# Two small copies on GpSimd moved ahead of the next names and gather in a mixture-of-experts loop

**Profiler page.** The page is one execution under the profiler, slowest core; times in us unless marked ns, Lnnn a source line. Parts: engine busy times, 40 slices in busy tenths (PEclk is TensorE's granted clock), DMA queues, the critical chain, the costliest instruction groups (busy, mean ns, idle before and its releaser), DMA issues.

```text
span 1229.3 us, 18223 instructions
## 1 busy us (share of the span) xinstructions
PE 1170.6 (95%) x6582; PEld 881.7 (72%) x6582; DVE 909.1 (74%) x905; ACT 744.4 (61%) x777; POOL 317.7 (26%) x276
## 2 busy tenths in 40 slices
PE   4999999999999999999798999999999999999994
PEld 3777777776788888788565777777777777777761
DVE  4366666656476578556697989898989989898966
ACT  6265656555452336323466777877787787778744
POOL 1000000000211110103145454445444534543420
PEclk9999999999899999999888999999999999999999
DMA  5210100000311031743499999999999999999978
GB/s 188 70 35 18 35 18 20 18 18 1 75 35 35 1 104 35 268 146 104 152 359 390 374 390 380 384 379 390 383 381 385 384 381 381 388 387 385 380 261 317
DMA packets 83202, 271.59 MB, mean 221 GB/s; under 512 B 15680, under 2 KB 45408, under 8 KB 58576
## 3 DMA queue, kind: packets, MB, share of 16 engines
q1 hardware_dynamic: 72656, 247.82, 54.2%
q0 software_dynamic: 9344, 18.89, 4.7%
q10 hardware_dynamic: 1152, 4.19, 0.8%
HBM read 253.47 MB, written 25.79 MB: 227 GB/s over the span
## 4 chain that ended last, share of the span: by engine, by line
PE 51%; DMA 4%; issue 2%; DVE 2%; POOL 1%; ACT 0%; POOLq 0%; SPq 0%; DVEq 0%
PE ps L2437 27%; PE ps L2464 14%; PE ps L2000 5%; PE ps L2420 2%; DMA x_g<-h_dram,who 2%; PE ps L2429 1%; DMA slots<-h 1%; PE ps L1948 1%; DMA w_high<-y_dram 1%; DMA slots<-gf 1%; PE ps L1928 0%; DMA lists<-slots 0%; POOL who L1428 0%; DMA y_dram<-y,where 0%; PE ps L1923 0%
## 5 line engine op out<-in xcount | busy, mean ns | idle before, releaser
L2437 PE MATMUL ps<-w_high,in_hi 128*96 128x512 f32 x512 | 204.5, 399 | 0.5 <-DVE in_lo L2323 0.5
L2437 PE MATMUL ps<-w_lower,in_hi 128*96 128x512 f32 x512 | 202.4, 395 | 0.0
L2437 PE MATMUL ps<-w_high,in_lo 128*96 128x512 f32 x512 | 202.1, 395 | 0.0
L1437 POOL DMA_INDIRECT x_g<-h_dram,who x32 | 162.0, 5063 | 41.1 <-POOL who L1428 28.3
L2347 DVE TENSOR_TENSOR d_lo<-cat,d_hi 128x2048 fp32r<-128x2048 f32 x64 | 146.3, 2287 | 28.6 <-ACT d_hi L2241 28.6
L2309 DVE TENSOR_TENSOR w_lower<-w_raw,w_high 128x2048 fp32r<-128x2048 f32 x64 | 146.3, 2286 | 23.1 <-ACT w_high L2212 22.4
L2314 DVE TENSOR_TENSOR w_lower<-w_raw,w_high 128x2048 fp32r<-128x2048 f32 x64 | 143.4, 2279 | 0.0
L2218 ACT ACTIVATE w_high<-w_raw 128x2048 fp32r<-128x2048 f32 x62 | 118.8, 1918 | 23.8 <-PE ps L2437 23.4
L2241 ACT ACTIVATE d_hi<-cat 128x2048 fp32r<-128x2048 f32 x64 | 122.2, 1911 | 3.0 <-PE ps L2464 2.7
L2212 ACT ACTIVATE w_high<-w_raw 128x2048 fp32r<-128x2048 f32 x62 | 118.4, 1909 | 5.9 <-DMA w_raw<-exp_w_gate 3.9
L519 DVE TENSOR_TENSOR_SCAN prod<-cat,own 128x256 f32<-128x256 f32 (+7 forms) x64 | 83.4, 1345 | 37.0 <-ACT cat L446 36.9
(11 more groups left out here) (348 smaller groups left out, 2355.0 us busy)
## 6 DMA issues: line engine op xcount, KB each, us to landing
w_raw<-exp_w_gate SPq DMA_DIRECT2D x64, 1024.0 KB, 8.1
w_raw<-exp_w_up SPq DMA_DIRECT2D x64, 1024.0 KB, 9.6
cat<-exp_w_down SPq DMA_DIRECT2D x64, 1024.0 KB, 8.8
w_raw<-w_in SPq DMA_DIRECT2D x21, 512.0 KB, 3.9
xt<-x SPq DMA_DIRECT2D x8, 512.0 KB, 6.6
w_raw<-w_out SPq DMA_DIRECT2D x8, 512.0 KB, 6.9
x_g<-x SPq DMA_DIRECT2D x8, 512.0 KB, 4.4
x_dram<-cat SPq DMA_DIRECT2D x8, 512.0 KB, 5.4
```

Source lines behind the costliest of these rows:

```text
L1437: pool.indirect_dma_start(x_g[0:CAP, j, :], None, k["h2_dram"][:, :], bass.IndirectOffsetOnAxis(ap=names, axis=0), bounds_check=T - 1, oob ...
L2437: mm = pe.matmul(out, x_[:, n // 3, :], w_[:, n // 3, :], start=(n == 0), stop=(n == 3 * KD - 1))
```

**Starting point.**

| what | value |
|---|---|
| time, median of 3 (lowest to highest) | 1230.89 us (1230.01 to 1230.93) |
| span of the profiled execution | 1229.3 us |
| TensorE busy | 1170.6 us, 95% of the span |
| VectorE, ScalarE, GpSimd busy | 909.1 us (74%), 744.4 us (61%), 317.7 us (26%) |
| GpSimd gathers into `x_g`, 32: shortest, median, longest | 0.98, 5.24, 7.93 us |
| the same gathers, from issue to landing | 4.2, 12.9, 15.4 us |
| `where` copies, 32: shortest, median, longest | 0.20, 0.20, 4.55 us |
| waits of ScalarE's evictions seen by GpSimd ahead of its scatters, 32 in all | 252.9 us |

**Reference program.**

```python
h = rmsnorm(x, ln2_g[l])
# two experts of one group for each token; tokens are sorted into blocks by expert
xb = x_pad[slot_tok]
def expert_block(args):
    e, x_blk = args
    hidden = jax.nn.silu(x_blk @ exp_w_gate[e]) * (x_blk @ exp_w_up[e])
    return hidden @ exp_w_down[e]
y = yb * slot_gate
out = zeros.at[slot_tok].add(y)
```

**Patch.** In each of the loop's iterations, the wait for the scatter of block b-2 and the two copies of block b's places and weights stand first, ahead of the copy of the names of block b+3 and its gather. The number of instructions, the semaphores and their counts are the same, and so are the blocks after the loop.

```diff
             with pool.Fori(0, n_less) as i:
                 for j in range(2):
                     b = 2 * i + j
+                    pool.wait_ge(scattered[j], 16 * i + 16)
+                    pool.sem_inc(passed, 1)
+                    name_places(j, b)
                     pool.wait_ge(gathered[1 - j], 16 * i + 16 + 16 * j)
                     pool.wait_ge(more_in[j], 16 * i + 16)
                     pool.sem_inc(passed, 1)
...
                     gather(1 - j)
-                    pool.wait_ge(scattered[j], 16 * i + 16)
-                    pool.sem_inc(passed, 1)
-                    name_places(j, b)
                     pool.wait_ge(where_made, 2 * b + 2)
                     pool.wait_ge(y_done, b + 3)
```

**Estimate beforehand.** TensorE was taken to bound the steady loop at 17.71 us a block, with change only in the first iteration: 1230.9 + 2.2 (later gather) + 0.5 (lower clock) = 1233.6 us, 8 times in 10 between 1230.3 and 1236.0.

**Effect.** Run time went up by 0.69%.

The changed kernel takes 1239.59 us (median of 4, 1237.59 to 1243.3), against 1230.80 us for the kernel before beside it: a ratio of 1.0069, 95% interval 1.0058 to 1.0081. It is slower by 8.79 us. The two profiled executions, whose spans the table gives, differ by 6.7 us.

The account below looks back on a forecast made before the run.

Parts of the forecast that it names:

- In the steady loop nothing changes: Steady loop: TensorE sets the block's 17.71 us without a wait; GpSimd has about 8 us to spare, so the copies change nothing.
- The chain of waits behind the late eviction goes: First iteration: eviction's 5.41, VectorE's 4.24 and TensorE's 4.70 us waits go; the gather's landing caps the gain at about 0.3.
- The gather gets through when VectorE's large subtractions pause: First iteration: the gather seems to get through only in such pauses; it ended 0.9 us after the first down split.
- The next pause lasts from 653.6 to about 654.8, and the gather ends in it, only 2.2 us later than before: First iteration: VectorE pauses until the up product is taken; the gather ends at 654.5, lands near 662.0, adding 2.2 us.
- If the gather misses this pause, about 5.6 us more, near 1239: First iteration: missing that pause, the gather waits for the next two subtractions, about 5.6 us more, near 1239; no separate chance.
- TensorE's lower clock costs 0.5 us more: First iteration: TensorE's longer idle stretch may cost 0.5 us more at its lower clock.

**Why the prediction was wrong.**

The forecast was 1233.6 us, with eight chances in ten between 1230.3 and 1236.0; the measured time is 1239.59 us, against 1230.80 before. The main cause is one gather in the loop's first iteration. It is 14.87 us long instead of 7.92, because VectorE's subtractions with two operands in SBUF, which make the low parts of the weights, hold it up, and the two gaps among them, 0.52 and 0.53 us long, were not enough for it; TensorE then waits 12.52 us for its rows, where it had waited 0.31. With the first block alone put back in the old order, the kernel took 1230.98 us, the time of before.

- **In the steady loop nothing changes: right.** A block takes 17.71 us in both traces. The old order in the first block alone, with the new order in all others, gives a ratio of 0.9999 (0.9989 to 1.0009).
- **The chain of waits behind the late eviction goes: right, and worth nothing.** The eviction no longer waits (5.41 us before), VectorE's two subtractions for the down weights (the down splits) follow each other, and TensorE's wait for the hidden rows went from 4.70 to 0.38 us. TensorE needs the gathered rows next, and they were already 0.31 us late. The wait moved there and grew.
- **The gather gets through when VectorE's large subtractions pause: right.** With two more subtractions of 128x512 put into the changed kernel between the two down splits, one operand in PSUM, the gather took 7.67 us and the kernel 1231.98 us. With both operands in SBUF, at the same place and of the same length, it took 16.08 us and the kernel 1240.40 us. The Trainium skill, page "SBUF — State Buffer", section "Who interferes with whom", says that a VectorE instruction with two SBUF inputs contends with a GpSimd instruction that reads SBUF, and one with at most one SBUF input, outside the two-port modes, does not. This pair of runs agrees, 16.08 us against 7.67. Only the forecast's word "only" is too strong: one gather of another run ended 0.35 us into such a subtraction (last section).
- **The next pause lasts from 653.6 to about 654.8, and the gather ends in it, only 2.2 us later than before: wrong, and this is the step that failed.** The forecast let VectorE wait for TensorE's up product until the end that the trace gives for its last matrix product, 653.9, and made a pause of about 1.2 us out of that. After the change VectorE began to take the product at 652.58, as soon as its second down split was over, and 0.35 us ahead of the end that the trace gives for the last product (653.31 - 0.38 = 652.93); such ends are modelled. So the pause was only that multiplication, 0.53 us, from 652.65 to 653.18. The gather didn't end in it and was held by the two subtractions for the up weights (the up splits) as well, 4.48 us. In all six traces the gather of this iteration ended 0.88 to 0.90 us behind the last such subtraction. Here it ended at 658.54, and its rows landed 7.96 us later.
- **If the gather misses this pause, about 5.6 us more, near 1239: this branch came about.** Its mechanism was right and its price close: with the 2.2 us it had 7.8 us of delay, and the two waits of TensorE grew by 7.89. That its total lies so near 1239.59 us is in part luck, as the medians differ by 0.9 us more than the waits explain. The error was to hold it for unlikely and to leave it outside the range. The gap of 0.5 us between two subtractions that the gather had missed already in the kernel before (646.43 to 646.95) should have made a narrow pause doubtful.
- **TensorE's lower clock costs 0.5 us more: it cost about 0.3.** The nine matrix products behind the wait and the turn of the gathered rows took 3.84 us at a granted clock of 0.50, the 1.2 GHz level, against 3.50 us at 0.58 before; in a steady block they take 2.08 us at 1.00, the 2.4 GHz level.

The sum as measured: from the first down product of block 0 to that of block 1, TensorE took 664.88 - 639.15 = 25.73 us before and 671.93 - 638.18 = 33.75 us after, 8.02 us more. Of that 7.89 us are the two waits. The spans of these two executions differ by only 6.7 us, mainly because the one after began its first down product 0.97 us sooner; the medians differ by 8.79 us. What makes up these differences of about 1 us is not shown.

**What to carry to other kernels.**

When two waits end one after the other on the same engine, removing the first gains only up to the end of the second; here the room was 0.31 us. An idle stretch of VectorE can be the gap through which GpSimd's indirect DMA gets its turn, so look at what ends those before closing it. Where a gather has to get through between subtractions with two SBUF operands, look which gaps have let it through so far and which not (here one of 1.12 us did, and nine of ten of 0.51 to 0.53 us did not), hold the gaps that the new order leaves against them, and read when an engine goes on from the start of its own row, not from the modelled end of a matrix product.

**What the runs showed of the hardware that was not expected.**

- A gap of about half a microsecond between such subtractions mostly gives the gather nothing that can be seen. In the trace after the change it passed gaps of 0.52 and 0.53 us (645.45 to 645.97, 652.65 to 653.18) and still ended 0.88 us after the subtractions that followed. In the six traces nine such gaps, of 0.51 to 0.53 us, went by like that.
- One did not. In the kernel with only the first block in the old order, the loop's second gather ended 0.87 us behind a gate split, but the gap was 0.52 us, and its last 0.35 us lay under the next split. So a gap as long as the gather isn't needed in every case; which gaps are enough stays open:

```profile
663.94 2.28 DVE L2320 TENSOR_TENSOR w_lower<-w_raw,w_high 128x2048 fp32r<-128x2048 f32 x1
664.12 2.97 POOL L1437 DMA_INDIRECT x_g<-h_dram,who  x1 [1.27 <-issue]
666.74 2.28 DVE L2320 TENSOR_TENSOR w_lower<-w_raw,w_high 128x2048 fp32r<-128x2048 f32 x1
```

- A gather that was under way before the subtraction began was not held. Ahead of the loop, in the kernel before, one started at 617.95, 0.18 us ahead of a gate split (618.13 to 620.41), and took 0.96 us.
- Scatters are held in the same way. In the kernel with the two extra subtractions from PSUM, the scatter began at 652.35, 0.09 us behind the start of VectorE's next split, and took 8.04 us, until 660.39; the next scatter, which met no such subtraction, took 0.93 us. The kernel's time was none the longer for it (1231.98 us, a ratio of 1.0000).
- A plain DMA issued by GpSimd, without a list of rows, was not held. In the steady loop after the change one was issued in 0.55 us under a down split, and the copy behind it, which reads SBUF, ended only with the split:

```profile
697.28 1.14 POOL L2150 DMA_INDIRECT y_dram<-y,where  x1 [8.23 <-issue]
699.28 0.55 POOL L2189 DMA_DIRECT2D lists<-slots  x1 [0.87 <-issue]
699.83 0.74 POOL L2156 CAST where<-lists 96x1 uint32 x1
```

```profile
698.24 2.29 DVE L2347 TENSOR_TENSOR d_lo<-cat,d_hi 128x2048 fp32r<-128x2048 f32 x1 [0.65 <-ACT d_hi L2241]
```

The split ends at 700.53 and the copy at 700.57.
